# The last expert slot's gate table, store and additions, the places for squares, and the order of filler pieces in the second attention, in a three-block transformer kernel

## The diff under test

It has five parts.

1. `last_table` takes nine operations on DVE: five on tables of 128x8 or 128x4 (is the place in the last slot; place and gate of the one choice that is), and four of 128x128. Before it took 13: one small, eight of 128x128 and four additions of 128x128. Not every step waits for the one before it now (`lane.step` has no wait, `step` has one).
2. SP stores the 14th slot's rows after the load of p8, not after that of p10.
3. `part_mixed` stands at DVE's steps 4, 6, 11 and 13 (`PART_AT`).
4. The squares of `row_statistics` go round four places: two of `sq` and two of `t2`.
5. In `attention2` a step of PE is now: scores of the next step, six pieces at once, turn, the values of the step before, and at a head's last step the transposes of the next head's V. Before, the six pieces stood in three pairs, and the values of a step right behind its own turn and two pieces.

```diff
-                    if p == (13 if t < SLOTS - 1 else 10) and t >= 1:
+                    if p == (13 if t < SLOTS - 1 else 8) and t >= 1:
                         slot_out(stored)
...
-                        last = pe.matmul(bank[4][:, t:t + 1], sq[:, i % 2, t * P:(t + 1) * P], mean_w[:, 0:1],
+                        last = pe.matmul(bank[4][:, t:t + 1], squared[i % 4][:, t * P:(t + 1) * P], mean_w[:, 0:1],
...
                 for s in range(STEPS2):
-                    fill(FILL // 3)
                     if s + 1 < STEPS2:
                         scores2(s + 1)
-                    fill(FILL // 3)
+                    fill(FILL)
+                    turn(s)
+                    if s >= 1:
+                        values(s - 1)
                     if s % ST == 3 and s + 1 < STEPS2:
                         values_turned(s // ST + 1)
-                    turn(s)
-                    fill(FILL // 3)
-                    values(s)
+                values(STEPS2 - 1)
...
-                    if i >= 2:
-                        act.wait_ge(sq_used, i - 1)
-                    act.activation(sq[:, i % 2, :], H[:, k, :], ACT.Square).then_inc(lsq_ready, 1)
+                    if i >= 4:
+                        act.wait_ge(sq_used, i - 3)
+                    act.activation(squared[i % 4], H[:, k, :], ACT.Square).then_inc(lsq_ready, 1)
...
-                    step(dve.tensor_scalar(last_pos[:, :], posk[:, :], float(-(SLOTS - 1) * P), None, ALU.add))
+                    at_last = float((SLOTS - 1) * P)
+                    places = posk[:, :].rearrange("p (k t) -> p k t", t=ST)
+                    step(dve.tensor_scalar(last_here[:, :, :], places, at_last, None, ALU.is_ge))
+                    lane.step(dve.tensor_tensor(last_pos[:, :, :], last_here[:, :, :], places, ALU.mult))
+                    step(dve.tensor_tensor(last_g[:, :, :], last_here[:, :, :], g12[:, :, :], ALU.mult))
+                    lane.step(dve.scalar_tensor_tensor(out=last_pos[:, 0, :], in0=last_pos[:, 0, :], scalar=-at_last,
+                                                       in1=last_pos[:, 1, :], op0=ALU.add, op1=ALU.add))
+                    step(dve.tensor_tensor(last_g[:, 0, :], last_g[:, 0, :], last_g[:, 1, :], ALU.add))
                     for t in range(ST):
-                        for k in range(2):
-                            step(dve.tensor_scalar(hot_k[:, :] if k else hot[:, t, :], iota[:, :],
-                                                   last_pos[:, k * ST + t:k * ST + t + 1], g12[:, k, t:t + 1],
-                                                   ALU.is_equal, ALU.mult))
-                        ins = dve.tensor_tensor(hot[:, t, :], hot[:, t, :], hot_k[:, :], ALU.add)
-                        if t < ST - 1:
-                            step(ins)
+                        ins = dve.tensor_scalar(hot[:, t, :], iota[:, :], last_pos[:, 0, t:t + 1], last_g[:, 0, t:t + 1],
+                                                ALU.is_equal, ALU.mult)
                     ins.then_inc(lg_ready, 1)
+                PART_AT = (4, 6, 11, 13)
...
-                        if p >= 11 and p % 2:
-                            part_mixed(p // 2 - 5)
+                        if p in PART_AT:
+                            part_mixed(PART_AT.index(p))
```

More of the change, by code:

```diff
@@ L351, in build @@
         zsum = at("zsum", [P, ST, 2], at_hl + 13568)
-        last_pos = at("last_pos", [P, 2 * ST], at_hl + 13600)
+        last_here = at("last_here", [P, 2, ST], at_hl + 13600)
+        last_pos = at("last_pos", [P, 2, ST], at_hl + 13632)
         hot_T = at("hot_T", [P, S], at_hl + 11520)
-        hot_k = at("hot_k", [P, P], at_hl + 13664)
+        last_g = at("last_g", [P, 2, ST], at_hl + 13664)
         XH = [at(f"XH{r}", [P, KT, P], at_h + 4096 * r, F32R) for r in range(2)]
@@ L439, in build @@
                 turnf = sb("turnf", [ROT, S], stack=s2)
+        squared = [sq[:, 0, :], sq[:, 1, :], t2[:, 0, :], t2[:, 1, :]]
         norm_ssum = {1: Psw[:, 0, 0, :], 2: gu[:, 0, :], 3: Psw[:, 0, 0, :]}
```

## The program it belongs to

```
def moe_swiglu(h, w_router, wg, wu, wd):
    logits = (h @ w_router).astype(jnp.float32)
    top_v, top_i = lax.top_k(logits, TOP_K)
    w_top = jax.nn.softmax(top_v, axis=-1)
    gate = jnp.sum(jax.nn.one_hot(top_i, N_EXPERTS) * w_top[..., None], axis=-2)
    out = jnp.zeros_like(h)
    for e in range(N_EXPERTS):
        out = out + gate[..., e:e + 1] * swiglu(h, wg[e], wu[e], wd[e])
    return out
...
h = layer_norm(ALPHA * h + f, ln2_g[l], ln2_b[l])
...
h = rms_norm(x, g_norm[l]) * (1.0 + scale) + shift
o = dilated_attention_mixture(qh, kh, vh)             
```

## Baseline

| | us |
|---|---|
| median of 3 runs | 2396.32 |
| the runs | 2392.88, 2396.32, 10382.7 |
| the profiled execution's own time | 2387.53 |
| its span, first to last instruction | 2385.7 |
| PE busy | 2309.1 |
| DVE busy | 1457.0 |
| ACT busy | 1184.2 |
| POOL busy | 546.0 |

### One profiled run, no edit

One profiled execution on the slowest core, in us unless ns is written; L12 is line 12 of the kernel. 1 busy time (PEld: TensorE's weight loads), 2 busy tenths in 40 slices (PEclk: granted clock), 3 DMA queues, 4 the chain that ended last, 5 costly groups with the idle time before them and its releaser, 6 DMA issues.

```text
span 2385.7 us, 30582 instructions
## 1 busy us (share of the span) xinstructions
PE 2309.1 (97%) x11066; PEld 1839.3 (77%) x11066; DVE 1457.0 (61%) x2160; ACT 1184.2 (50%) x1615; POOL 546.0 (23%) x230
## 2 busy tenths in 40 slices
PE   6999999999999999999999999999989999999998
PEld 5766777788887766678888888888867788778786
DVE  5277675611162576689889888988887562354332
ACT  3244342222233344277777777777764743333333
POOL 3211333434422211210000000000022354432342
PEclk9999999999989999999999999999998999999999
DMA  7211237933334211379999999999971233222231
GB/s 219 63 45 45 63 107 232 278 88 92 110 91 110 63 45 45 120 280 382 369 386 388 383 361 388 386 386 364 376 257 54 85 101 97 82 69 71 63 97 62
DMA packets 321672, 435.51 MB, mean 183 GB/s; under 512 B 15088, under 2 KB 259232, under 8 KB 321568
## 3 DMA queue, kind: packets, MB, share of 16 engines
q1 hardware_dynamic: 301924, 402.58, 48.4%
q10 hardware_dynamic: 17340, 23.17, 3.1%
q0 software_dynamic: 2304, 8.39, 0.9%
HBM read 409.97 MB, written 22.02 MB: 181 GB/s over the span
## 4 chain that ended last, share of the span: by engine, by line
PE 85%; DVE 6%; DMA 4%; ACT 2%; issue 1%; POOL 0%; ACTq 0%; SPq 0%; DVEq 0%; POOLq 0%
PE bank L820 20%; PE bank L1216 18%; PE bank L824 10%; PE bank L1227 9%; PE bank L1092 5%; PE bank L1395 5%; DMA mod_raw<-in_w_mod_dram 2%; PE bank L1067 2%; PE bank L1128 2%; PE bank L1109 2%; PE bank L1235 1%; PE bank L861 1%; DVE mod_sum L2146 1%; PE bank L975 1%; PE bank L865 1%
## 5 line engine op out<-in xcount | busy, mean ns | idle before, releaser
L760 POOL TENSOR_TENSOR rest<-raw,head 128x1024 fp32r<-128x1024 f32 (+1 forms) x210 | 524.6, 2504 | 1066.9 <-ACT head L1525 1036.4
L2434 DVE TENSOR_TENSOR rest_m<-raw_m,head_m 128x1408 fp32r<-128x1408 f32 (+1 forms) x405 | 576.5, 1456 | 85.9 <-ACT head_m L1595 80.5
L1595 ACT ACTIVATE head_m<-raw_m 128x1408 fp32r<-128x1408 f32 (+1 forms) x405 | 495.6, 1251 | 108.8 <-DMA raw_m<-in_moe_wu_dram 38.9
L1525 ACT ACTIVATE head<-raw 128x1024 fp32r<-128x1024 f32 (+1 forms) x210 | 225.6, 1077 | 257.2 <-PE bank L824 186.3
L820 PE MATMUL bank<-HH,head 128*128 128x512 f32 x760 | 309.6, 407 | 7.4 <-ACT head L1525 4.1
L820 PE MATMUL bank<-HL,head 128*128 128x512 f32 x760 | 304.5, 401 | 0.0
L1216 PE MATMUL bank<-head_m,XH 128*128 128x512 f32 x720 | 277.8, 386 | 0.8 <-DVE rest_m L2434 0.8
L1216 PE MATMUL bank<-rest_m,XH 128*128 128x512 f32 x720 | 271.1, 377 | 0.0
L1216 PE MATMUL bank<-head_m,XL 128*128 128x512 f32 x720 | 271.0, 376 | 0.0
L824 PE MATMUL bank<-HH,rest 128*128 128x512 f32 x760 | 192.7, 395 | 0.0
L820 PEld LDWEIGHTS bank<-HH,head 128*128 128x128 f32 x760 | 145.2, 191 | 48.4 <-issue 10.0
(11 more groups left out here) (441 smaller groups left out, 3858.8 us busy)
## 6 DMA issues: line engine op xcount, KB each, us to landing
raw_m<-in_moe_wg_dram SPq DMA_DIRECT2D x120, 704.0 KB, 8.3
raw_m<-in_moe_wu_dram SPq DMA_DIRECT2D x120, 704.0 KB, 7.3
raw_m<-in_moe_wd_dram SPq DMA_DIRECT2D x165, 512.0 KB, 5.3
raw<-in_w_in_dram SPq DMA_DIRECT2D x110, 512.0 KB, 4.0
raw<-in_w_o_dram SPq DMA_DIRECT2D x24, 512.0 KB, 4.0
mod_raw<-in_w_mod_dram ACTq DMA_DIRECT2D x12, 1024.0 KB, 6.5
raw<-in_ffn_wg_dram SPq DMA_DIRECT2D x22, 512.0 KB, 3.9
raw<-in_ffn_wu_dram SPq DMA_DIRECT2D x22, 512.0 KB, 3.8
```

Source lines behind the costliest of these rows:

```text
L760: pool.tensor_tensor(rest[slot][:, 0:kt, :], raw[slot][:, 0:kt, :], head[slot][:, 0:kt, :], ALU.subtract).then_inc(weights_split, 1)
L1525: act.activation(head[slot][:, 0:kt, :], raw[slot][:, 0:kt, :], ACT.Copy).then_inc(head_done, 1)
L1595: act.activation(head_m[at_ % HEADS_M][:, 0:w], raw_m[at_ % RAWS][:, 0:w], ACT.Copy) \
L2434: dve.tensor_tensor(rest_m[at_ % RAWS][:, 0:w], raw_m[at_ % RAWS][:, 0:w], head_m[at_ % HEADS_M][:, 0:w], ALU.subtract).then_inc(gran_spli ...
```

## Measured

New time over old: 1.0036, so close to no change.

| | before | after |
|---|---|---|
| median, us | 2391.62 | 2399.71 |
| ratio, with its 95% interval | | 1.0036 (1.0025 to 1.0047) |
| profiled execution, us | 2387.53 | 2400.46 |
| span of that execution, us | 2385.7 | 2398.6 |
| mean granted clock | 0.982 | 0.978 |

The account below looks back on a forecast made before the run. PE, busy 2309.1 of 2385.7 us, was taken to bound the kernel. Last slot +7.1, squares 0 and attention -2.8 gave +4.3 us, on the median 2396.3 + 4.3 = 2400.6 us, range 2390 to 2410.

Parts of the forecast that it names:

- the bound by 2%: Whole kernel: every case lies within the 2%, 48 us, that a measurement can tell; beyond it 0.01 faster, 0.01 slower.
- The table, 2.1 us: Last slot's gate table on DVE: takes 2.1 us (between 1.7 and 2.3) where it took 4.46.
- 2.4 us of a path: Last slot: DVE is free of the table at 1737.4, not 1739.74, a saving of 2.4 us on a path to PE.
- The landing of the first tile's rows at 1747.0: Last slot: with the store 2.5 us sooner and gather latencies unchanged, the first tile's rows land at 1747.0.
- the wait worked out from it: DVE at step 4, from 1741.7: stands still 5.3 us until the rows land, with its queue behind it.
- the rival of gathers slow for being early: Last slot: gathers meet queued loads, each pair lands 3 us later; sum +7.3 to +10, 2405 us; chance 0.13.
- The products +8.2 us: Last slot: the products U begin at 1755.5 instead of 1747.35, from additions 5.1, waiting 5.3, less the table's 2.4.
- What comes back, -1.1 us: End of last slot: -0.6 for shorter waits, -1.0 for a sum that starts sooner, +0.5 for PE's pace.
- The store, 2.5 us: 14th slot's store, moved ahead of two loads: lands 2.5 us sooner (bounds 1.5 and 2.9), and the gathers start sooner.
- The squares, 0: Squares' sums: PE is what is slow, so more places gain 0 us, at best 0.3.
- The attention, -2.8 us: Second attention: seven waits for ACT's copy go, -3.2 us; the last wait grows, +0.4.
- The chain of 4.65 us: First step of each attention head: DVE has the probabilities ready after 4.65 us, within PE's 4.8 us of cover.

Follow-up runs that it names:

- e4: The kernel before with only the new gate table of nine operations; 2391.82 us, ratio 1.0007.
- e1: The changed kernel with the additions back at DVE's steps 11, 13, 15 and 17; 2391.02 us, ratio 1.0003.
- e5: The kernel before with only the 14th slot's store moved from behind the load of p10 to behind that of p8; 2390.57 us, ratio 0.9992.
- e11: The changed kernel with the old gate table of thirteen operations, additions at steps 4, 6, 11 and 13; 2394.18 us, ratio 1.0015.
- e12: The changed kernel with one more 128x4 one-input operation behind the gate table and a wait for its end; 2395.54 us, ratio 1.0020.
- e2: The kernel before with only the additions moved to steps 4, 6, 11 and 13; 2400.77 us, ratio 1.0040.
- e6: The kernel before with only four places for the squares; 2391.41 us, ratio 1.0006.
- e10: e9 with the additions at steps 8, 10, 12 and 14, right behind the products U; 2387.14 us, ratio 0.9983.
- e13: The changed kernel with one more 128x4 two-input operation behind the gate table and no wait for it; 2400.04 us, ratio 1.0042.
- e3: The kernel before with only the new order of a step in the second attention; 2388.30 us, ratio 0.9989.
- e9: e1 with ACT copying the last slot's rows ahead of the three heads of the next weights; 2384.22 us, ratio 0.9966.
- e14: e9 with the small one-input operation and the wait of e12 behind the table; 2386.24 us, ratio 0.9980.

## Review

### Why the prediction was right and where it was off

The time lies in the range, the sign and the bound by 2% were right, and the mechanism (DVE waits for the gathers at step 4, with the products behind it) is what the trace shows. The size was off by half: +8.6 for +4.3 us.

- *The table, 2.1 us.* The nine operations took 1.87 us (1737.55 to 1739.42). Right. That 2.4 us of a path came free (2.7 in e4) was wrong twice: with the additions at step 4, DVE only waits the longer, and without them (e4, e1) the copy of the rows stands behind heads whose loads set the pace.
- *The landing of the first tile's rows at 1747.0.* This is the step that failed, and with it the wait worked out from it: 5.3 us were forecast ahead of the first addition and 9.80 measured. On the same scale (2.27 us taken off) it was 1751.2. Of these 4.2 us, 2.5 are the first gather's 3.63 us for 1.11, which set back the second, and 1.7 its way from issue to landing, 8.7 us for 7.0. I had bounds on the store and none on the gather's own time; the rival of gathers slow for being early had the right consequence, but for the larger part another cause. That the latencies of before would stay was the other error: e5, where nothing but the store moved and no gather was held, gained 1.2 us of landing for the 2.5 forecast.
  For this smaller part the Trainium skill, DMA: Bandwidth & Descriptors, in Queues, rings and completion order, with its rule that a DMA engine takes turns between queues that have work, had the sign: issued 4.2 to 4.8 us behind the table's start (e5, e11, e12) the second gather took 8.6 to 8.8 us, at 7.2 us with the old store (before, e2, e6) 7.0 to 7.8, and at 10.6 us (e10) 6.1. But in the change, behind the held first one, it was issued at 7.2 us, no earlier than before, and took 8.7 all the same (e13: 8.0); what lengthened it there isn't shown.
- *The products +8.2 us.* They came 12.25 us later (24.32 - 12.07): the 8.2, and the landing's 4.2 less 0.1. The additions' 5.1 us and everything else in this chain were right.
- *What comes back, -1.1 us.* The sum started 11.7 us later, so 0.5 came back. DVE was indeed free at the end, but ACT was 0.6 us late for its copy, behind the same heads. Then PE took 3.62 us for 16 transposes that took 1.97 before, so the squares' sums began 12.9 us later. That isn't the additions' doing: those transposes took 1.96 to 1.97 us in e2 and e12, which have the additions at the new steps, and 3.46 and 3.62 in e1 and e5, which don't. The granted clock over them was 0.53 in the change and 1.00 before. What decides where it falls, no run shows.
- *The store, 2.5 us.* Right for the start of the gathers: the first one began 3.3 us behind the table's start and not 5.8. For the landing see above.
- *The squares, 0.* Right (e6).
- *The attention, -2.8 us.* e3 measured -2.6 (0.5 to 4.8), the traces -2.2 between its first piece and the last values. Seven stalls gone at 0.48 us, a last wait of 2.6 for 3.17 and not longer, but 0.7 us of a new wait ahead of the last turns, and last values at the lower clock. The chain of 4.65 us did fit into PE's 4.8.
- *The sum.* With the landing's term at its measured size, 4.3 + 4.2 = 8.5 us, which is the 8.6 measured. That the two agree so closely is luck: the interval is 2.6 us to either side, and in the two traces the kernels are 10.6 us apart from the table's start to the end, 1.65 of that for the slower transposes.

### What to carry to other kernels

Before work is put ahead of a hand-over in an in-order queue, ask when its data lands and not how long it takes: 5.1 us of additions cost 8 to 10 (e1 and e2 by the ratios). A cut in one engine's work is worth what the queue that ends last lets through: here nothing was seen of the table's 2.7 us until one copy was moved ahead of three heads that wait for loads, and then at most 1.6. And gathers that POOL writes are to be timed beside what DVE does in that moment.

### What the runs showed of the hardware

**A gather held by operations that are over.** With the new table POOL's first gather lasted until 0.84 us behind the end of DVE's unbroken run of rests, whatever its length: 3.63 us in the change (run to 1743.62, gather to 1744.46), 3.70 in e13, 4.50 in e4, 7.04 in e1, e9 and e10. The four one-input operations of the table had ended 1.4 us before the gather began, in e4 even 4.0 us. The Trainium skill, SBUF — State Buffer, in Who interferes with whom, says that a one-input DVE operation in its two-port mode holds the port pair that it shares with GpSimd for that whole instruction, and that an operation with two inputs in SBUF contends only with a GpSimd instruction that reads. By this the gather, which began later, would not be held, if it counts as one that doesn't read. (It takes its row numbers from `idx`, but before, with the same rests running, the first two gathers took 1.11 and 1.21 us, so two-input operations alone don't hold it.) The measurement differs: the hold lasts through the two-input rests that follow without a gap, and a gap of 0.03 us ahead of them prevents it (e12, e14).

A gap is not all that ends it. In e1, e4, e9 and e10 the products U follow the rests without a gap, and the gather ended in the midst of them. In e1:

```profile
1739.55 7.69 DVE L2436 TENSOR_TENSOR rest_m<-raw_m,head_m 128x1408 fp32r<-128x1408 f32 x6
1747.16 1.74 DVE L2450 TENSOR_TENSOR U<-sg,bank 128x512 f32<-128x512 f32 x3
```

```profile
1741.05 7.04 POOL L801 DMA_INDIRECT y_back<-y_rows,idx  x1 [697.31 <-DMA y_rows<-ys]
```

The gather ended at 1748.09. The products have one of their inputs in a bank of PSUM and the rests have both in SBUF; whether that is what ends the hold wasn't tested. That the wait behind the table prevents it was shown; whether by the gap it leaves or by the wait itself, and whether the port pair is what is held, was not.

**PE's clock behind an idle stretch.** The 16.95 us of waiting went with a granted clock of 0.50, which lasted 3 us into the down products. Before, where PE had waited 2.66 us, the first down product took 0.77 us and now it takes 0.80. The transposes of U took 2.58 us for 1.52, but from the first U to the first down product it was 3.3 us for 2.9, so of the longer idleness 0.5 us came on top there. In e1 and e9 the same 16 products with the gate table took 8.80 us behind a wait of 4.78 us and 7.43 behind one of 1.22: there a longer wait did cost more than its length.
